# Eight-core S5/pooling block: reordered E turns, readout tables and loads in the group loop, and sixteen closing weight units as three f32r products

**Profiler page.** One profiled execution on the slowest core, in us unless ns is written; L12 is line 12 of the kernel. 1 busy time (PEld: TensorE's weight loads), 2 busy tenths in 40 slices (PEclk: granted clock), 3 DMA queues, 4 the chain that ended last, 5 costly groups with the idle time before them and its releaser, 6 DMA issues.

```text
span 793.8 us, 12083 instructions; the slowest of 8 cores (773.2 to 793.8 us)
## 1 busy us (share of the span) xinstructions
PE 640.5 (81%) x4776; PEld 418.9 (53%) x4776; DVE 469.4 (59%) x727; ACT 237.0 (30%) x472; POOL 286.3 (36%) x425
## 2 busy tenths in 40 slices
PE   2644486989998999998879765688788987999994
PEld 0110143555887877787655444664556874534441
DVE  6989947375423476769477597579448868000104
ACT  3650625354821101101123242233245344000201
POOL 1004463936686111113288996522431410000000
PEclk9975579999999999999979886787788898868786
DMA  8989888897327788786989993479847755658661
GB/s 231 323 258 283 295 239 243 274 271 236 94 69 212 227 226 247 232 245 193 293 226 300 305 280 96 141 181 297 246 138 214 234 169 142 224 210 263 214 194 53
DMA packets 74835, 175.01 MB, mean 220 GB/s; under 512 B 8565, under 2 KB 29301, under 8 KB 73881
## 3 DMA queue, kind: packets, MB, share of 16 engines
q1 hardware_dynamic: 55066, 138.45, 58.5%
q10 hardware_dynamic: 14688, 20.39, 8.4%
q0 software_dynamic: 5024, 15.41, 5.8%
HBM read 152.12 MB, written 22.09 MB: 219 GB/s over the span
## 4 chain that ended last, share of the span: by engine, by line
PE 41%; DMA 24%; DVE 22%; issue 5%; SPq 3%; POOL 2%; ACT 2%; ACTq 1%; DVEq 0%; POOLq 0%
DMA gate_w<-in_ada_gate 10%; PE ps L671 7%; PE ps L624 6%; DMA ada_buf<-in_ada_mod 5%; PE ps L659 5%; PE ps L708 4%; PE ps L634 4%; DVE x_in L1284 3%; PE ps L505 2%; PE ps L807 2%; SPq L350 2%; DMA gate_row<-in_gate_bias 2%; PE ps L506 2%; DMA w<-in_w_z 2%; PE ps L507 2%
## 5 line engine op out<-in xcount | busy, mean ns | idle before, releaser
L505 PE MATMUL ps<-h,w_hi 128*128 128x512 f32 (+1 forms) x384 | 144.3, 376 | 9.3 <-DVE w_lo L1267 9.2
L506 PE MATMUL ps<-h,w_hi 128*128 128x512 f32 (+1 forms) x384 | 139.7, 364 | 0.0
L507 PE MATMUL ps<-h,w_lo 128*128 128x512 f32 (+1 forms) x384 | 138.8, 361 | 0.0
L505 PEld LDWEIGHTS ps<-h,w_hi 128*128 128x128 f32 x384 | 74.3, 193 | 39.8 <-issue 18.0
L507 PEld LDWEIGHTS ps<-h,w_lo 128*128 128x128 f32 x384 | 74.1, 193 | 11.6
L506 PEld LDWEIGHTS ps<-h,w_hi 128*128 128x128 f32 x384 | 74.2, 193 | 10.7
L539 PE MATMUL ps<-ada_buf,cs 128*2 128x256 f32 x512 | 47.8, 472 | 35.5 <-DMA ada_buf<-in_ada_mod 29.7
L708 PE MATMUL ps<-X,E 128*128 128x160 f32 x256 | 51.2, 368 | 26.6 <-issue 19.4
L624 PE MATMUL ps<-w,h_own 128*128 128x512 f32 x128 | 67.3, 675 | 2.2 <-DMA w<-in_w_z 2.2
L843 ACT ACTIVATE w_hi<-w_raw 128x512 fp32r<-128x512 f32 (+1 forms) x32 | 21.9, 689 | 149.2 <-DMA w_raw<-in_w_ssm 112.2
L708 PEld LDWEIGHTS ps<-X,E 128*128 128x128 f32 x256 | 46.9, 242 | 30.3 <-issue 22.9
(11 more groups left out here) (272 smaller groups left out, 1172.3 us busy)
## 6 DMA issues: line engine op xcount, KB each, us to landing
ada_buf<-in_ada_mod SPq DMA_DIRECT2D x64, 512.0 KB, 6.6
gate_w<-in_ada_gate SPq DMA_DIRECT2D x32, 512.0 KB, 5.6
w<-in_w_z SPq DMA_DIRECT2D x32, 512.0 KB
w<-in_out_w SPq DMA_DIRECT2D x32, 512.0 KB
x_in<-in_xT SPq DMA_DIRECT2D x8, 1280.0 KB, 18.3
et_scr<-et_out POOLq DMA_DIRECT2D x32, 256.0 KB, 5.3
ET<-et_scr ACTq DMA_DIRECT2D x16, 512.0 KB, 8.0
w<-in_w_pool SPq DMA_DIRECT2D x16, 512.0 KB
```

Of the source, the lines that this page charges most:

```text
L505: pe.matmul(dst, wh, ah, start=start, stop=False, skip_group_check=True)
L506: pe.matmul(dst, wh, al, start=False, stop=False, skip_group_check=True)
L507: return pe.matmul(dst, wl, ah, start=False, stop=stop, skip_group_check=True)
```

**Starting point.**

| | before |
|---|---|
| median of 3 runs | 794.51 us (794.06 to 798.21) |
| profiled execution, its own time | 795.65 us |
| span of its slowest core (core 1) | 793.8 us |
| spans of the eight cores | 773.2 to 793.8 us |
| TensorE busy | 640.5 us (81%) |
| VectorE / ScalarE / GpSimd busy | 469.4 / 237.0 / 286.3 us |
| DMA | 175.01 MB, mean 220 GB/s |
| mean granted TensorE clock, core 1 | 0.855 |

**Computes.**

```python
y = (_s5_readout(hs_f, c_re[0], c_im[0]) + _s5_readout(hs_b, c_re[1], c_im[1])).astype(u_ssm.dtype)
y = jax.nn.gelu(y + d_skip * u_ssm)
y1, y2 = jnp.split(y @ glu_w + glu_b, 2, axis=-1)        # 1024 -> 2048
ssm_out = y1 * jax.nn.sigmoid(y2)
branch = jnp.concatenate([pool_out, ssm_out], axis=-1) * jax.nn.silu(z)
mix = branch @ out_w                                      # 2048 -> 2048
x = x + gate[:, None] * mix
return _rmsnorm(x, final_g)
```

**Modification.** In the loop: the second half of E for group q+1 is turned right behind the strips, ahead of the units that follow them (except in the groups that open a batch), into columns 320 to 447 of the four state banks, which are free once `s_read` and `own_copied` have come, and no longer into bank 4 behind `strip_evicted`. `readout_tables(q + 1)` is formed ahead of `scan`. The taps of group q-1 are laid ahead of the eviction of the strip. X is loaded ahead of the first b and c tables, E's tables one by one between them, and the decay tables WT1 to WT3 at q = 1. For the last group `STRIP_AT` is now FILL, so its remaining filling unit, the branch turn, comes ahead of the strips.

At the end: the eight glu units and out units 8 to 15 are done as three f32r matmuls per 128x512 piece in place of one float32 matmul. ScalarE copies each weight half to a high part (ring of three buffers), VectorE subtracts it to give the low part in the place of the weights; y and the second half of the branch are parted in the same way. The last group of units that is worked through column by column has three units and not four. The buffers' placement (left out below) puts the high parts into regions that are dead after the loop.

```diff
@@ -48,7 +48,8 @@
 END_ORDER = (4, 0, 1, 5, 2, 3)
-LAST = 4
+LAST = 3
+HIS = 3
@@ -261,6 +274,9 @@
+
+        PARTED = [u for u in range(FILL, len(UNITS)) if UNITS[u][0] == "glu" or UNITS[u][1] >= 8]
+        PART = {u: n for n, u in enumerate(PARTED)}
@@ -283,7 +299,7 @@
-        STRIP_AT = [max(FILL_BEFORE[q], FILL_BEFORE[q + 1] - 1) for q in range(NQ)]
+        STRIP_AT = [max(FILL_BEFORE[q], FILL_BEFORE[q + 1] - 1) for q in range(NQ - 1)] + [FILL]
@@ -296,6 +312,12 @@
+
+        def turned(q, ri):
+
+            if q > 0 and ri:
+                return ps[:, 0:GQ, 2 * NC:2 * NC + 128]
+            return ps[:, 4 + ri, :].rearrange("p (g n) -> p g n", g=GQ)
@@ -433,8 +455,6 @@
             sp.wait_ge(sm("w_used"), W_TILES)
-            for i in range(1, NBAT):
-                sp.dma_start(WT[i][:, :, :, :], wt_scr[:, GB * i:GB * (i + 1), :, :]).then_inc(sm("tables_back"), 16)
             sp.wait_ge(sm("u_stored0"), U_DMAS * NM // 2)
@@ -460,6 +480,8 @@
                 if q == 1:
+                    for i in range(1, NBAT):
+                        sp.dma_start(WT[i][:, :, :, :], wt_scr[:, GB * i:GB * (i + 1), :, :]).then_inc(sm("tables_back"), 16)
@@ -569,9 +591,12 @@
                 elif ri == 1:
-                    pe.wait_ge(sm("strip_evicted"), q)
+                    pe.wait_ge(sm("s_read"), q)
+                    pe.wait_ge(sm("own_copied"), q)
+                elif q >= 2:
+                    pe.wait_ge(sm("strip_evicted"), q - 1)
                 for g in range(GQ):
-                    mm = pe.transpose(ps[:, 5 if q == 0 and ri else 4, 128 * g:128 * (g + 1)], ET[q % 3][:, ri, g, :], ident[:, :])
+                    mm = pe.transpose(turned(q, ri)[:, g, :], ET[q % 3][:, ri, g, :], ident[:, :])
                 mm.then_inc(sm("e_turned"), 1)
@@ -598,9 +623,24 @@
+            def products(u, first, last):
+
+                kind, i, _ = UNITS[u]
+                pe.wait_ge(sm("end_lo_ready"), 2 * PART[u] + 1 + (first >= 2))
+                high, low = (y_hi[:, i, :], y_lo[:, i, :]) if kind == "glu" else (br_hi[:, i - 8, :], br_lo[:, i - 8, :])
+                bank, end = (4, 7) if kind == "glu" else (0, KT - 1)
+                w_high, w_low = w_hi3[PART[u] % HIS], w_lo3[SLOT[u]]
+                for n in range(first, last):
+                    cols = slice(NB * n, NB * (n + 1))
+                    pe.matmul(ps[:, bank + n, :], high, w_high[:, cols], start=False, stop=False)
+                    pe.matmul(ps[:, bank + n, :], high, w_low[:, cols], start=False, stop=False)
+                for n in range(first, last):
+                    mm = pe.matmul(ps[:, bank + n, :], low, w_high[:, NB * n:NB * (n + 1)], start=False, stop=i == end)
+                return mm
+
...
                 kind, i, j = UNITS[u]
-                if u in TURN:
+                if u in TURN and u not in PART:
                     w = w3[SLOT[u]]
@@ -653,10 +693,10 @@
                         glu_bias(2, 4)
-                    for n in range(4):
-                        if n == 2:
-                            middle(mm)
-                        mm = pe.matmul(ps[:, 4 + n, :], yT[:, i, :], w[:, NB * n:NB * (n + 1)], start=False, stop=i == 7)
+                    for half in range(2):
+                        if half:
+                            mm.then_inc(sm("half_used"), 1)
+                        mm = products(u, 2 * half, 2 * half + 2)
                 else:
@@ -664,11 +704,15 @@
                     if i == 8:
-                        pe.wait_ge(sm("brT_ready"), 2)
-                    for n in range(4):
+                        pe.wait_ge(sm("br_lo_ready"), 1)
+                    for n in range(4) if i < 8 else ():
                         if n == 2:
...
                         mm = pe.matmul(ps[:, n, :], brT[:, i, :], w[:, NB * n:NB * (n + 1)], start=i == 0, stop=False)
+                    for half in range(2) if i >= 8 else ():
+                        if half:
+                            mm.then_inc(sm("half_used"), 1)
+                        mm = products(u, 2 * half, 2 * half + 2)
                 mm.then_inc(sm("unit_used"), 1)
@@ -678,7 +722,7 @@
                 else:
-                    pe.wait_ge(sm("yT_ready"), 2)
+                    pe.wait_ge(sm("y_lo_ready"), 2)
                 for n in range(first, last):
@@ -688,7 +732,7 @@
                 else:
-                    pe.wait_ge(sm("yT_ready"), 1)
+                    pe.wait_ge(sm("y_lo_ready"), 1)
                 for t in range(L):
@@ -769,9 +813,12 @@
                 strips(q)
+                late = q % QB == 0 and q > 0
+                if q + 1 < NQ and not late:
+                    turn_e(q + 1, 1)
                 for u in range(STRIP_AT[q], FILL_BEFORE[q + 1]):
                     unit(u)
-                if q + 1 < NQ:
+                if q + 1 < NQ and late:
                     turn_e(q + 1, 1)
@@ -801,10 +848,7 @@
                 for u in range(FILL + 24 - LAST, FILL + 24):
-                    if n in (0, 2):
-                        pe.wait_ge(sm(f"{'half' if n == 0 else 'unit'}_loaded{SLOT[u]}"), 16 * (LOADS[u] + 1))
-                    i = UNITS[u][1]
-                    mm = pe.matmul(ps[:, n, :], brT[:, i, :], w3[SLOT[u]][:, NB * n:NB * (n + 1)], start=False, stop=i == KT - 1)
+                    mm = products(u, n, n + 1)
                 mm.then_inc(sm("out_done"), 1)
@@ -936,11 +980,10 @@
                     act.wait_ge(sm("s_done"), q - 1)
-                act.activation(E[q % 2][:, :, ri, :], ps[:, 5 if q == 0 and ri else 4, :].rearrange("p (g n) -> p g n", g=GQ), ACT.Copy).then_inc(sm("e_ready"), 1)
+                act.activation(E[q % 2][:, :, ri, :], turned(q, ri), ACT.Copy).then_inc(sm("e_ready"), 1)
             act.wait_ge(sm("w_used"), W_TILES - 3)
-            for q in range(3):
-                load_et(q)
+            load_et(0)
             for ri in range(2):
@@ -948,8 +991,9 @@
             for p in range(2):
+                load_x(p)
                 load_first_bc(p)
-                load_x(p)
+                load_et(p + 1)
             act.wait_ge(sm("w_used"), W_TILES)
@@ -1025,7 +1069,7 @@
                 for n in range(2):
-                    e = act.activation(yT[:, GQ * half:GQ * (half + 1), :].rearrange("p g (c t) -> p t g c", t=L)[:, 4 * n:4 * n + 4, :, :],
+                    e = act.activation(y_hi[:, GQ * half:GQ * (half + 1), :].rearrange("p g (c t) -> p t g c", t=L)[:, 4 * n:4 * n + 4, :, :],
                                        ps[:, 6 + n, :].rearrange("p (t g c) -> p t g c", t=4, g=GQ)[:, :, :, 0:OC], ACT.Copy)
@@ -1074,17 +1118,20 @@
                     units_out(FILL_BEFORE[q], STRIP_AT[q])
+                if q > 0:
+                    lay_taps(q - 1)
                 if q + 1 < NQ:
...
                 store_taps(q)
+                late = q % QB == 0 and q > 0
+                if q + 1 < NQ and not late:
+                    e_evict(q + 1, 1)
                 units_out(STRIP_AT[q], FILL_BEFORE[q + 1])
-                if q + 1 < NQ:
+                if q + 1 < NQ and late:
                     e_evict(q + 1, 1)
...
                     load_et(q + 3)
-                if q > 0:
-                    lay_taps(q - 1)
                 if q in (0, 2):
@@ -1098,16 +1145,32 @@
+
+            def end_hi(m):
+
+                u = PARTED[m]
+                if m >= HIS:
+                    act.wait_ge(sm("unit_used"), PARTED[m - HIS] + 1)
+                for half in range(2):
+                    cols = slice(D // 2 * half, D // 2 * (half + 1))
+                    act.wait_ge(sm(f"{'unit' if half else 'half'}_loaded{SLOT[u]}"), 16 * (LOADS[u] + 1))
+                    act.activation(w_hi3[m % HIS][:, cols], w3[SLOT[u]][:, cols], ACT.Copy).then_inc(sm("end_hi_ready"), 1)
+
+            for m in range(8 + HIS - 1):
+                end_hi(m)
             act.wait_ge(sm("unit_used"), FILL + 15)
...
             for n in range(2):
-                e = act.activation(flat(brT[:, 8 + 4 * n:12 + 4 * n, :]), ps[:, 6 + n, :], ACT.Copy)
+                e = act.activation(flat(br_hi[:, 4 * n:4 * n + 4, :]), ps[:, 6 + n, :], ACT.Copy)
             e.then_inc(sm("brT_ready"), 1)
+            end_hi(8 + HIS - 1)
             for n in range(4):
...
                 act.activation(gate_bc[:, NB * n:NB * (n + 1)], ps[:, 4 + n, :], ACT.Copy).then_inc(sm("gate_ready"), 1)
+            for m in range(8 + HIS, len(PARTED)):
+                end_hi(m)
             for n in range(4):
@@ -1532,19 +1595,43 @@
                 slots(q)
+                if q + 1 < NQ:
+                    readout_tables(q + 1)
                 if q % QB == QB - 1:
                     scan(q // QB)
-                if q + 1 < NQ:
-                    readout_tables(q + 1)
             assert pooled_at <= min(q for q in range(NQ) if FILL_BEFORE[q + 1] == FILL)
+            for half in range(2):
+                dve.wait_ge(sm("yT_ready"), half + 1)
+                for n in range(2):
```

(36 more changed lines are left out.)

**Effect.** Run time went down by 2.7%.

The changed kernel takes 773.59 us in the median of 4 runs (771.13 to 784.39). Its ratio to the kernel before is 0.973, with a 95% interval of 0.9661 to 0.9799: 2.7% faster, 16 to 27 us. The forecast was 765 us, with a range of 751 to 782. The 784.39 us run and the profiled execution of the kernel before fell into a slower state that some executions show, so the one stands outside the ratio and the other may lengthen the stretches before by a few us.

The account below looks back on a forecast made before the run. The prediction took TensorE to bound loop and closing units, through its waits and passes. From 794.5 us it took 15 for the loop and 17 for the closing units, added 2.5, and came to 765 us, range 751 to 782.

Parts of the forecast that it names:

- 15 us for the loop: Loop: 9 us from tables first and taps laid earlier, plus 6 us from E's second half turned earlier, together 15 us.
- 14.5 net for the parting: Closing units: sixteen parted units fall from 71.2 to 54 us, a gain of 17 us, less 2.5 us of added costs.
- Weights that come late cost about 1 us: Closing units: late weights add about 1 us; ScalarE and VectorE, almost idle there, should keep up.
- the product's price: Closing units: 0.24 us per 512 columns, so 192 passes cost 46 us at clock 1.00, about 60 at 0.77; 54 taken.
- the forecast's 232 GB/s: Closing units: the transfer rate before the change, against 309 GB/s that a parted unit of 1.05 MB in 3.4 us asks for.
- The forecast's way to a slower kernel: Closing units: at 200 GB/s, 16.8 MB take 84 us; with the loop's gain lost, 807 us. Slower by over 0.5%: chance 0.03.
- The parting of the branch adds 1.5 us: Closing units, before unit 8: parting the branch adds about 1.5 us.
- 9 us for the tables ahead of the scan and the taps laid earlier: Loop: strips' 10.8 us wait goes, next states come about 5 us sooner; taps take most of 5.2 us before the readout.
- 6 us for E's second half: Loop: states wait 17.9 us in 13 places; turning E's second half earlier hides its eviction outside batch openers, gaining 6 us.

**Why the prediction's total held while two of its terms did not.**

**The outcome and its cause.** The time fell to 0.973 (0.9661 to 0.9799) of that before, 773.6 us. The cause is the loop: with its edits and those of the loads ahead of it alone the kernel took 772.2 us (0.9723, 0.9652 to 0.9793), and with the closing products parted alone 793.6 us (0.9991, 0.9954 to 1.0028). The largest share of it that is shown is one of the smaller edits: the taps, which the readout of a finished batch multiplies with X, are loaded earlier in ScalarE's program, ahead of the strip's eviction and of a 512 KB load of E's table on the same queue. With that edit alone the kernel before took 781.7 us (0.9846, 0.9766 to 0.9926), and with that edit alone undone the changed kernel took 793.1 us (0.9976, 0.9927 to 1.0026). That is 12 us gained and 20 us lost, but the intervals of the two overlap, and the traces order them the other way: from the states of group 4 to the end of the loop, where the change gains 24.8 us, the taps alone gain 15.8 and the taps put back lose 7.8. So the traces put the taps at 8 to 16 us. Part of the 20 us isn't theirs: in its profiled execution the kernel with the taps put back began the loop 5.4 us later, ahead of any taps. Tables, E's second half and taps, put back one by one, lose 14.1 of the 24.8 us there; how the rest is shared between them, and with the edits not tried alone (the loads ahead of the loop, the last group's strips), stays open.

**The forecast's total.** The forecast counted 15 us for the loop and 14.5 net for the parting, and came to 765 us; 773.6 lies within its range of 751 to 782. This was luck, two errors of opposite sign: the loop gave about 22 us and the parting nothing.

**Weights that come late cost about 1 us: the step that failed.** The forecast took the product's price as TensorE's. That price was right: with a quarter of the weights' bytes and the same arithmetic, the eight glu units took 23.4 us on every core, 96 products of 0.24 us, the price of the same passes in the first projection (u) of the kernel before. With the full bytes they took 42.9 us, and 38.0 before the change. The transfers thus cost 19.5 us in the glu stretch alone.

The limit stood in the trace of the kernel before. There the loads of glu weights ran at 209 and 211 GB/s with a DMA share of 0.51 and 0.52 (690 to 710 us, core 1), which is 5.0 us for a unit of 1.05 MB, while TensorE's plain products asked for one each 4.5 us (36.2 us for eight). The stretch of 720 to 760 us on which the forecast's 232 GB/s rests has loads of out weights in it. The forecast also read the slowest core, whose TensorE never idles at the end; on six others it idled 4 to 12 us in the glu stretch, which was 34.9 us on one core and 45.1 on another. Parted products ask for a unit each 2.9 us, so they could only wait. In the whole change the halves of the glu units come 2.5 us apart at first, which is that same rate, and about 4.6 us apart once the next out weights are in flight (222 GB/s in all at a share of 1.04, against 275 GB/s at 0.83 for loads of out weights 50 us earlier). Whether it is those later loads that slow the ones ahead of them, and how, was not tried. The forecast's way to a slower kernel named the right mechanism, transfers at 200 GB/s, but gave it too little weight in the sum.

The Trainium skill ("DMA: Bandwidth & Descriptors", section "Why a DMA increments its semaphore by 16 and not by 1") says that a transfer is spread over the largest number of engines, up to 16, that divides the slowest dimension of both sides. The glu weights are read through a pattern whose slowest dimension is 8, which by that rule is 8 of 16 engines; the shares of 0.51 in both traces agree. No run here changed the pattern.

**The parting of the branch adds 1.5 us.** The middle, between glu and the last eight units, grew by 7.9 us, from 7.3 to 15.2. On ScalarE the sigmoid stood behind the parting of two later units' weights, and waited for their transfers: with the sigmoid ahead of them the middle took 9.6 us. So 5.6 us were an order of instructions on an engine that was nearly idle, and 2.3 us the parting itself. The last eight units gained 5.1 us (30.5 to 25.4). On the old loop the parting thus moved the three stretches by -0.6, +7.5 and -4.6 us, and on the new loop by +3.1, +7.9 and -5.0: what the last units gained, the first two stretches lost, and the parting gave nothing.

**9 us for the tables ahead of the scan and the taps laid earlier.** The largest wait of the loop, 10.8 us of the strips for the tables, went as forecast, and the stretch from the states of group 3 to those of group 5 became longer all the same, 53.7 us against 49.6. Ahead of that place, in the step from group 3 to 4, TensorE now waits up to 14.2 us for the slot sums of group 3, which wait for the gate's bias row; with the three decay tables issued ahead of it that row takes 20.9 us, and 16.5 with them behind it. The lead of 7 us with which group 3 starts, mostly by X being loaded first, is lost there. The taps gave theirs at the readouts of the first two batches, in the steps from group 5 to 6 and from 9 to 10, which together became 11.9 us shorter, and 10.1 us with the taps alone moved.

**6 us for E's second half.** From group 4 to the end of the loop, E put back behind the units costs 3.4 us, and the ratio 0.9766 (0.9601 to 0.993) against 0.973 says 3 us within a wide interval. The tables put back cost 2.9 us in the same stretch; their ratio, 0.9833 (0.9597 to 1.0069), doesn't tell 0 from 20 us. Of the loop's three named edits only that of the taps is shown to matter.

**What to carry to other kernels.**

Before a product is made cheaper, compare the rate at which its operand arrives with the new rate at which it will be used, for each stream by itself: a DMA share near one half at a steady 209 GB/s, beside 290 GB/s for another stream a little earlier in the same trace, was the limit to be seen ahead of time. A small transfer that someone waits for should be issued ahead of the large ones on its queue that nobody waits for yet; here moving one line past a strip's eviction and a 512 KB load was worth more than a rewritten set of products. When a wait is removed, look at the stretch around it and not at the wait: the 10.8 us wait here went, and a wait of 14.2 us came up one group ahead of it.

**What the runs showed of the hardware that was not expected.**

- Loads of equal bytes on the same queue ran at 275 GB/s (share 0.83) for one weight and 207 GB/s (share 0.51) for another; the two sources differ in their layout, which no run changed.
- Halves of 512 KB that had come 2.5 us apart came 3.9 to 4.9 us apart on all eight cores as soon as other loads, issued later on the same queue, were in flight. The total was then 222 GB/s at a share of 1.04 (core 3). That the later loads did it fits in time, and was not tried by itself.
- A bias row of 8 KB took 16.6 us from issue to use, and 20.9 us with three more tables issued ahead of it; issued ahead of them, 16.5 us. The Trainium skill ("DMA: Bandwidth & Descriptors", section "Queues, rings and completion order") says that each DMA engine takes a queue's descriptors in ring order, with which these three numbers agree.
- The parted products ran at a granted clock of 0.96 where they were fed (660 to 700 us, with a quarter of the bytes), and the plain ones at 0.79 before (720 to 760 us), and at 0.81 with the loop's edits alone on two cores whose TensorE was busy without a break (705 to 735 us). Whether it is the kind of product that does this was not tried.
